# Four low halves of gate weights move to GpSimd, and three small reorderings of ScalarE and VectorE come with them

### What does this kernel compute?

```python
    proj = jnp.einsum("bsd,de->bse", rmsnorm(x, g_mix[l]), w_in[l])
    (q_s, k_s, v_s, q_d, k_d, v_d, q_i, k_i, w_i, q_m, gate_logits) = jnp.split(
        proj, split_points, axis=-1)
    ...
    o_swa = sliding_window_attention(q_s, k_s, v_s, sinks[l])
    o_dsa = dsa_attention(q_d, k_d, v_d, q_i, k_i, w_i * idx_scale)
    o_mem = memory_cross_attention(q_m, mkv[:, :, 0], mkv[:, :, 1])
    gates = jax.nn.sigmoid(gate_logits + b_gate[l]).reshape(B, S, N_BRANCH, D_MODEL)
    merged = (gates[:, :, 0] * jnp.einsum("bse,ed->bsd", o_swa, w_proj_swa[l])
              + gates[:, :, 1] * jnp.einsum("bse,ed->bsd", o_dsa, w_proj_dsa[l])
              + gates[:, :, 2] * jnp.einsum("bse,ed->bsd", o_mem, w_proj_mem[l]))
    x = x + jnp.einsum("bsd,de->bse", merged, w_out[l])
    ...   # MLP, then the second block
```

### What was edited?

The low halves of gate units 4, 6, 8 and 10 go from VectorE to GpSimd, which takes them ahead of its other work; a low half still waits for the one before it when either is GpSimd's. On VectorE gate 3's low half goes ahead of the first maxima, gates 7, 9 and the second and third low halves of attention outputs change places with their neighbours. On ScalarE the second group's exponentials (`("E", 1)`) go ahead of the first group's copies (`("T", 0)`), the rounding of gate 6 goes behind a tanh, and the roundings of gates 9 and 11 go ahead of `("T", 2)` and `("T", 3)`. TensorE's order stays.

```diff
--- before.py
+++ after.py
@@ -124,10 +124,10 @@
         ("G", 11, 0), ("G", 11, 1)]
 
 ACT1 = [("G", 1, 0), ("G", 1, 1), ("R", "gate", 4), ("E", 0), ("G", 2, 0), ("G", 2, 1), ("R", "gate", 5), ("G", 3, 0),
-        ("T", 0), ("E", 1), ("G", 3, 1), ("R", "gate", 6), ("G", 4, 0), ("O", 0), ("G", 4, 1), ("T", 1),
+        ("E", 1), ("T", 0), ("G", 3, 1), ("G", 4, 0), ("R", "gate", 6), ("O", 0), ("G", 4, 1), ("T", 1),
         ("R", "gate", 7), ("E", 2), ("G", 5, 0), ("G", 5, 1), ("R", "gate", 8), ("O", 1), ("G", 6, 0), ("G", 6, 1),
-        ("T", 2), ("R", "gate", 9), ("E", 3), ("G", 7, 0), ("G", 7, 1), ("R", "gate", 10), ("O", 2), ("G", 8, 0),
-        ("G", 8, 1), ("T", 3), ("R", "gate", 11), ("G", 9, 0), ("G", 9, 1), ("R", "pswa", 0), ("O", 3), ("G", 10, 0),
+        ("R", "gate", 9), ("T", 2), ("E", 3), ("G", 7, 0), ("G", 7, 1), ("R", "gate", 10), ("O", 2), ("G", 8, 0),
+        ("G", 8, 1), ("R", "gate", 11), ("T", 3), ("G", 9, 0), ("G", 9, 1), ("R", "pswa", 0), ("O", 3), ("G", 10, 0),
         ("G", 10, 1), ("R", "pswa", 1), ("G", 11, 0), ("G", 11, 1), ("R", "pdm", 0)]
 
 
@@ -216,7 +216,7 @@
 EXTRA = SPLIT
 LAST = {("wout", 3), ("md", MLP_CHUNKS - 1), ("so", 7), ("wo", 3)} | {("w2", f, FFN_CHUNKS - 1) for f in range(N_FFN)}
 SECOND = {("mu", 1), ("w3", 0, 0), ("sv", 1), ("w3", 1, 0), ("kv", 5), ("q", 0), ("w3", 3, 0)}
-BY_POOL = SECOND | {("pdm", 1)}
+BY_POOL = SECOND | {("gate", i) for i in (4, 6, 8, 10)} | {("pdm", 1)}
 
 
 def plan_split_slots():
@@ -2277,27 +2277,23 @@
             low_unit(("gate", 1))
             low_unit(("gate", 2))
             index()
+            low_unit(("gate", 3))
             maxima(0)
-            low_unit(("gate", 3))
             maxima(1)
             normalize(0)
-            low_unit(("gate", 4))
             select(0)
             low_unit(("gate", 5))
             normalize(1)
             low_out(0)
             maxima(2)
-            low_unit(("gate", 6))
             select(1)
+            low_unit(("gate", 7))
             normalize(2)
-            low_unit(("gate", 7))
+            low_out(1)
             maxima(3)
-            low_unit(("gate", 8))
-            low_out(1)
             normalize(3)
+            low_out(2)
             low_unit(("gate", 9))
-            low_out(2)
-            low_unit(("gate", 10))
             low_unit(("gate", 11))
             low_out(3)
             low_unit(("pswa", 0))
@@ -2711,6 +2707,8 @@
                            allow_slow_non_contiguous=True).then_inc(pos_in, 16)
             pool.dma_start(sinks[:], t["sinks"].partition_broadcast(P)).then_inc(sink_ld, 16)
 
+            for i in (4, 6, 8, 10):
+                low_unit(("gate", i))
             pool.wait_ge(tile_done, TILES[("T", 3, 3)][2] + 1)
             load_rows(2)
             low_unit(("pdm", 1))
```

### What does the profiler show before the change?

How to read it: one execution, slowest core, us unless ns; L and a number is a source line. 1 busy time by engine, 2 the same in 40 slices (tenths; PEclk the granted TensorE clock), 3 DMA queues, 4 the chain that set the end, 5 groups by cost and what they waited for, 6 DMA issues and landing times.

```text
span 1477.7 us, 25324 instructions
## 1 busy us (share of the span) xinstructions
PE 1433.2 (97%) x10484; PEld 1314.5 (89%) x10484; DVE 932.9 (63%) x1367; ACT 659.7 (45%) x834; POOL 77.7 (5%) x74
## 2 busy tenths in 40 slices
PE   7999988999999999999999999999999998999997
PEld 6999977899899999998889999999999886799996
DVE  5889477555656556658775556646555667765556
ACT  5667443433434344553344434425344457543342
POOL 0000141000020000100020000100000200100000
PEclk9999999999999999999999999999999999999999
DMA  7543554776676566565366556567566530465661
GB/s 252 159 144 115 186 166 138 226 219 206 222 243 224 194 198 217 177 189 187 115 203 200 187 188 215 187 192 238 191 198 194 155 140 2 143 217 187 194 199 58
DMA packets 191526, 268.43 MB, mean 182 GB/s; under 512 B 5740, under 2 KB 164752, under 8 KB 191182
## 3 DMA queue, kind: packets, MB, share of 16 engines
q1 hardware_dynamic: 186336, 250.05, 52.5%
q0 software_dynamic: 4224, 15.91, 3.1%
q10 hardware_dynamic: 878, 1.21, 0.3%
HBM read 261.92 MB, written 4.19 MB: 180 GB/s over the span
## 4 chain that ended last, share of the span: by engine, by line
PE 85%; DVE 9%; ACT 3%; DMA 2%; issue 1%; POOL 0%; DVEq 0%; ACTq 0%
PE bank L771 83%; DVE split L2031 2%; DMA ring<-in_ffn_w 2%; PE bank L794 2%; ACT split L1560 1%; DVE resid L2108 1%; DVE resid L2116 1%; DVE stats L2087 1%; DVE resid L2085 1%; ACT act_out L1583 0%; DVE arena L2627 0%; DVE stats L2045 0%; DVE msq L2094 0%; DVE arena L2228 0%; DMA resid<-in_x 0%
## 5 line engine op out<-in xcount | busy, mean ns | idle before, releaser
L2031 DVE TENSOR_TENSOR split<-ring,split 128x2048 fp32r<-128x2048 f32 x216 | 493.4, 2285 | 369.8 <-ACT split L1560 369.3
L771 PE MATMUL bank<-hT_hi,split 128*128 128x256 f32 (+1 forms) x3984 | 697.9, 278 | 3.5 <-DVE split L2031 2.5
L771 PEld LDWEIGHTS bank<-hT_hi,split 128*128 128x128 f32 (+1 forms) x3984 | 607.2, 188 | 11.4 <-issue 5.3
L1560 ACT ACTIVATE split<-ring 128x2048 fp32r<-128x2048 f32 (+1 forms) x224 | 428.2, 1912 | 349.9 <-PE bank L771 315.8
L771 PE MATMUL bank<-hT_lo,split 128*128 128x256 f32 (+1 forms) x1992 | 551.2, 277 | 0.0
L771 PEld LDWEIGHTS bank<-hT_lo,split 128*128 128x128 f32 (+1 forms) x1992 | 373.9, 188 | 2.2
L771 PE MATMUL bank<-split,hid_hi 128*128 128x512 f32 x992 | 286.6, 395 | 0.0
L771 PEld LDWEIGHTS bank<-split,hid_hi 128*128 128x128 f32 x992 | 182.9, 188 | 38.1 <-issue 0.8
L771 PE MATMUL bank<-split,hT_hi 128*128 128x256 f32 (+1 forms) x896 | 175.1, 295 | 7.5 <-DVE split L2031 4.7
L771 PE MATMUL bank<-split,hid_lo 128*128 128x512 f32 x496 | 158.3, 392 | 0.0
L771 PEld LDWEIGHTS bank<-split,hT_hi 128*128 128x128 f32 x896 | 142.3, 190 | 15.5 <-issue 5.6
(11 more groups left out here) (216 smaller groups left out, 960.3 us busy)
## 6 DMA issues: line engine op xcount, KB each, us to landing
ring<-in_ffn_w SPq DMA_DIRECT2D x132, 1024.0 KB, 5.3
ring<-in_w_in SPq DMA_DIRECT2D x19, 1024.0 KB, 5.3
ring<-in_w_mlp_in SPq DMA_DIRECT2D x16, 1024.0 KB, 5.8
ring<-in_w_mlp_out SPq DMA_DIRECT2D x16, 1024.0 KB, 4.9
ring<-in_sgu_w_in SPq DMA_DIRECT2D x16, 1024.0 KB, 5.4
ring<-in_sgu_w_out SPq DMA_DIRECT2D x8, 1024.0 KB, 4.9
ring<-in_kv_w SPq DMA_DIRECT2D x6, 1024.0 KB, 5.3
ring<-in_w_out SPq DMA_DIRECT2D x4, 1024.0 KB, 5.2
```

Source lines behind the costliest of these rows:

```text
L771: ins = pe.matmul(o, lhsT, rhs, start=start, stop=stop)
L1560: act.activation(halves(q if i is None else q + BODY, n)[0], ring[:, u % SLOTS, 0:n], ACT.Copy).then_inc(hi_ready, 1)
L2031: dve.tensor_tensor(lo, ring[:, u % SLOTS, 0:n], hi.bitcast(F32), ALU.subtract).then_inc(split_ready, 1)
```

### How long did it take before?

| | |
|---|---|
| time, median of 3 runs (lowest to highest) | 1482.04 us (1479.43 to 1482.84) |
| profiled execution: time / span in the trace | 1479.43 / 1477.7 us |
| granted TensorE clock, mean | 0.989 of full |
| busy: TensorE, VectorE, ScalarE, GpSimd | 1433.2, 932.9, 659.7, 77.7 us |
| low halves on VectorE (L2031) | 216, mean 2285 ns |
| low halves on GpSimd (L2692) | 8, mean 4651 ns |

### Faster or slower?

The edit cost 1.0% of the run time.

The kernel became slower: 1496.11 us, median of 5 (1490.82 to 1497.70), against 1479.46 us before in the same comparison, a ratio of 1.0102 with a 95% interval of [1.0079, 1.0126]. The medians lie 16.6 us apart and the means 15.1 us (1495.54 against 1480.41), where 7 were forecast; the time is outside the range given. The profiled execution took 1494.49 us with a span of 1492.7 us, 15.0 us over the span before. The executions of the changed kernel lie in the order of their mean granted TensorE clock: 1490.82 us at 0.988 of full, the profiled one at 0.986, 1497.70 us at 0.982. Busy time of VectorE fell from 932.9 to 930.4 us, that of GpSimd rose from 77.7 to 95.9 us; neither sum says anything of the end.

The account below looks back on a forecast made before the run. TensorE was taken as the bound in the stage of the change; losses of 1.6 + 3.8 + 1.7 less 0.2, near 7 us, gave 1489.0 us, range 1484.0 to 1492.5 us, with slower at 0.83.

Parts of the forecast that it names:

- That TensorE had nothing to gain: Stage from 85 to 172 us: TensorE waits once, 0.2 us, so relieving VectorE gains at most 0.2 us.
- The copies of group 0's transposed probabilities held back by the exponentials: ScalarE, 107.1 to 111.1 us: group 1's exponentials put ahead delay a copy 4.0 us; TensorE stalls about 3.8 us.
- Gate 3's low half ahead of the first maxima: First maxima start about 2.2 us later; TensorE's second score pair waits for their bank, losing about 1.6 us.
- Gate 11's rounding ahead of the last copies: ScalarE: the 1.96 us rounding precedes group 3's copies; the gate half behind those transposes loses about 1.7 us.
- gate 9's rounding would cost nearly nothing: ScalarE: the rounding precedes group 2's copies, but a score pair stands between and hides nearly all of the delay.
- The slower GpSimd halves are ready in time: Low halves moved to GpSimd: slower there, but ready in time by this order; no cost in the sum.
- The way to the other side: Waits absorb each other and later waits on low halves shrink: 1480.5 us; chances given are faster 0.05, same 0.12.

### Why was the prediction wrong?

The direction and most of the waits were foreseen; the size was not, 7 us forecast against 16.6 us between the medians. Two steps failed: each wait of TensorE was priced as idle time alone, and the low halves on GpSimd were taken as free. The main cause of the slowdown is the reordering, above all of ScalarE: with the reorderings alone and every low half on VectorE the kernel took 1492.4 us against 1480.7 us (ratio 1.0085), while the four low halves on GpSimd alone took 1481.0 us (ratio 1.0010, with an interval that includes no difference). Within it, the exponentials of group 1 ahead of the copies of group 0 cost most: that swap alone on the kernel before took 1488.0 us. The two parts, reorderings and GpSimd halves, do not add up to the whole: under the new order GpSimd's operations cost TensorE 3.3 us (below), where it was 1.3 us late in the run with them alone.

- **That TensorE had nothing to gain.** Right: it had waited 0.2 us in this stage, and taking four low halves from VectorE gave nothing back.
- **The copies of group 0's transposed probabilities held back by the exponentials, 3.8 us.** Right in mechanism and in idle time: the gate half behind the transposes waited 3.94 us for the PSUM bank, in the changed kernel and with the swap alone. But this step failed by pricing the wait as idle time only. Behind it TensorE was granted half its clock for about 5 us, and it lost another 2.5 us over the next two gate halves. The swap's price in the stage is about 6.5 us: with it alone in the kernel before, TensorE was 6.56 us late at the end of the stage.
- **Gate 3's low half ahead of the first maxima, 1.6 us.** Right in mechanism, too small. The second of the three score pairs waited 1.67 us for its bank, but the third then had to wait for the next one, and TensorE was 2.2 us late behind them. The forecast counted the first bank only. With all low halves on VectorE the clock fell behind this wait as well: the following gate half took 5.2 us (97.52 to 102.68 us) where it took 2.9 us before.
- **Gate 11's rounding ahead of the last copies, 1.7 us.** Right: 1.42 us of wait, 1.66 us lost. In the changed kernel the profile names GpSimd for it, whose operation happened to end at 167.37 us as the first copy, started at 166.98 us, ended too; without any of the four halves on GpSimd the same 1.42 us went to the copy. That gate 9's rounding would cost nearly nothing was right too: no wait for those copies shows.
- **"The slower GpSimd halves are ready in time", so free.** This step failed. They were ready in time, but GpSimd's operation held VectorE. The normalization of group 2 took 6.54 us instead of 2.19 us, and TensorE lost 2.84 us at the transposes that need it. With gate 8's low half back on VectorE it took 2.19 us and that loss was gone. An earlier operation of GpSimd held a small step behind the first maxima, 3.19 us instead of 0.17 us; the maxima of group 1 came later by it, and TensorE lost 0.44 us at the last score pair that needs a bank from them.
- **The sum.** Forecast 1.6 + 3.8 + 1.7 less 0.2, near 7 us. Shown in the stage: 2.2 (first maxima) + 3.8 (exponentials) + 2.5 (clock) + 3.3 (VectorE held by GpSimd) + 1.7 (gate 11) + 0.2 (the rest), 13.7 us. Of these, the swap was measured by itself and gate 8's half was put back by itself; the other terms are read off the traces. The profiled execution lost 1.3 us more behind the stage, where the clock fell at different places in the two traces (from 650 to 700 us 0.94 before and 1.00 after, from 1200 to 1250 us 0.97 and 0.92). Executions of the changed kernel took longer at a lower mean granted clock, up to 1497.70 us at 0.982; where it was lower in those without a trace stays open, and with it the rest of the 16.6 us. Runs of the kernel before lie between 1477.9 and 1485.6 us.
- **The way to the other side,** that the waits would absorb each other: they did not. TensorE had next to no idle time in this stage to absorb them with, and its lateness grew at each of them, from 2.69 us behind the first score pairs to 13.67 us at the end.

### What carries over to other kernels?

Where an engine is busy throughout and its order is fixed, a reordering on an engine that feeds it should be checked against each PSUM bank it releases: a 4 us block of work put ahead of a copy came back as a 3.9 us wait. The price of such a wait on TensorE is the idle time and what it loses at half clock behind it, here 1.4 to 2.5 us more in the four kernels with that wait. Work moved to GpSimd should be laid beside VectorE's SBUF-to-SBUF `tensor_scalar` operations in the timeline, not only beside its own deadline.

### What did the runs show of the hardware?

VectorE's `tensor_scalar` from SBUF to SBUF stood still while a GpSimd `tensor_tensor` ran: a 128x8 one took 3.19 us instead of 0.17 us and ended with GpSimd's operation, and eight of 128x256 took 6.54 us in the changed kernel and 6.59 us with the GpSimd halves alone, instead of 2.19 us. Of the eight the first alone is longer, 4.70 us instead of 0.34 us in the changed kernel. With the GpSimd halves alone two more of 128x8 took 0.86 and 0.43 us and ended with GpSimd's operation too. The excess of the eight, 4.35 and 4.40 us, is nearly the whole of GpSimd's 4.55 us, so this is no sharing. The maxima, which read PSUM, kept their pace beside it: from 94.80 us they went on every 0.27 us under the GpSimd operation that started at 95.67 us. The Trainium skill's page "SBUF — State Buffer", section "Who interferes with whom", says that `tensor_scalar` can enter a mode that takes the port pair which VectorE shares with GpSimd, and that whoever issues first holds it for the whole instruction while the other fully blocks. The traces agree, with the 4.35 and 4.40 us above.

TensorE's granted clock went to 0.50 of full in a wait of 3.94 us, in the changed kernel and with the swap alone, and stayed there for about 5 us of work behind it. It fell right behind the same wait in the two other kernels that have it, the reorderings alone and gate 8's half back on VectorE, and the two gate halves that follow took 1.4 to 2.5 us longer in the four; in the two kernels without such a wait the clock stayed at 1.00 from 85 to 175 us. Behind a wait of 1.65 to 1.67 us it fell in two kernels (the reorderings alone, and gate 8's half back on VectorE) and stayed at full in the changed kernel: the gate half behind it took 5.16 and 4.55 us in the two, 2.93 us in the third. So one short wait can cost about 2 us more or nothing; which it will be, these runs, with one trace of each kernel, do not tell.
